# Weighted values of an attention stage with the values stationary, two heads in two halves of the array

## What was changed

The exponentials are divided by their row sums before they are turned: VectorE takes the reciprocal of a step's row sums and multiplies the exponentials by it, in place. The copy of the turned probabilities moves from VectorE to ScalarE, and they are kept for three heads. For the weighted values, the values of a head (128 keys x 64) are now stationary and the turned probabilities move, 128 columns for the prompt and 256 for the sample; two heads of a pair go to the lower and upper 64 columns of the array, once per pair and not per step. The result comes out feature-major and is copied into `mT`, so that the turning of `o_tok` goes. The gated projection goes into another tile, `gated_a`, and is copied into `mT` at the start of VectorE's part in a later block.

```diff
                     def turn_probs(i):
-                        pe.wait_ge(*read(("s", i)))
+                        pe.wait_ge(*following(pe, "shared_out"))
                         out = rotating(("pt", i))
...
-                    def weigh_values(i):
...
-                        ins = matmuls(pe, ps[:, B_PV + t, c:c + V_A],
-                                      [(probsT[:, i % 2, P * k:P * k + P], v_a[:, k0 + k, h, :]) for k in range(k1 - k0)])
...
+                    def weigh_values(j):
+                        out = claim(pe, ("pv", j), B_PV + j % N_PV)
+                        for h in (2 * j, 2 * j + 1):
+                            for t in range(NT):
+                                pe.wait_ge(*read(("pt", NT * h + t)))
+                        for c in range(2):
+                            h = 2 * j + c
+                            pe.matmul(out[V_A * c:V_A * c + V_A, 0:P], v_a[:, 0, h, :], probsT[:, h % 3, 0:P], start=True, stop=True)
+                        for k in range(NKT - 1):
+                            for c in range(2):
+                                h = 2 * j + c
+                                ins = pe.matmul(out[V_A * c:V_A * c + V_A, P:T], v_a[:, 1 + k, h, :],
+                                                probsT[:, h % 3, P + 2 * P * k:P + 2 * P * (k + 1)],
+                                                start=(k == 0), stop=(k == NKT - 2))
+                        ins.then_inc(*makes(("pv", j)))
...
-                        if i >= 1:
-                            weigh_values(i - 1)
+                        if i >= 1 and i % (2 * NT) == 0:
+                            weigh_values(i // (2 * NT) - 1)
...
                 @block.scalar
+                    def turned(i):
...
+                        act.activation(out, src, ACT.Copy).then_inc(*reads(("pt", i)))
...
+                        if j >= 0:
+                            turned(j)
...
                 @block.vector
-                    def turned(i):
...
+                    def share_out(i):
+                        dve.wait_ge(*read(("s", i)))
+                        r = rsum[:, t, h:h + 1]
                         dve.reciprocal(r, r).then_inc(*counts("dve_step"))
                         dve.wait_ge(*counted("dve_step"))
+                        dve.tensor_scalar(probs[:, i % 3, 0:n], probs[:, i % 3, 0:n], r, None, ALU.mult
+                                          ).then_inc(*counts("shared_out"))
+                    def heads_out(j):
+                        dve.wait_ge(*made(("pv", j)))
+                        dve.tensor_copy(mT[:, j, :], bank(("pv", j))[:, 0:T]).then_inc(*reads(("pv", j)))
...
-                        if 0 <= j < len(STEPS):
-                            turned(j)
-                        if j >= 2:
-                            h, t = STEPS[j - 2]
-                            if h % 8 == 7:
-                                heads_out(t, h // 8)
+                        if 0 <= j + AHEAD - 1 < len(STEPS):
+                            share_out(j + AHEAD - 1)
+                        if j >= 1 and (j - 1) % (2 * NT) == 0:
+                            heads_out((j - 1) // (2 * NT) - 1) if j > 1 else None
...
-                    to_features(pe, "oa", o_tok)
+                    feature_major(pe, W_AO[0], ("ao", 0), mT)
                     modulation_features_pe(pe, ADA_FIRST + 1, rows_a[:, 1, :])
-                    project_pe(pe, W_AO, "ao", oT, "oa", lambda: modulation_pe(pe, ADA_FIRST + 2))
+                    modulation_pe(pe, ADA_FIRST + 2)
+                    feature_major(pe, W_AO[1], ("ao", 1), mT)
...
-                        dve.tensor_tensor(mT[:, d, :], s[:, 0:T], gT[d], ALU.mult).then_inc(*reads(((key, i), j)))
+                        dve.tensor_tensor(gated_a[:, d, :], s[:, 0:T], gT[d], ALU.mult).then_inc(*reads(((key, i), j)))
...
+                    dve.tensor_copy(mT[:, :, :], gated_a).then_inc(*counts("dve_step"))
+                    dve.wait_ge(*counted("dve_step"))
```

More of the change, by code:

```diff
@@ L129, in trunk_kernel @@
             "yoff_ready", "y_ready", "merged_ready", "chosen_ready", "iota_in", "sums_ready", "cleared", "starts_ready", "picked", "tokens_in", "hidden_ready", "moe_ready", "stored",
-            "sil_ready", "slots_ready", "rows_ready", "order_ready",
+            "sil_ready", "slots_ready", "rows_ready", "shared_out", "order_ready",
             "act_step", "dve_step", "pool_step")
@@ L562, in trunk_kernel @@
         sq2 = m_flat[:, 1536:1536 + KVL // P * T].rearrange("p (a b) -> p a b", b=T)
-        o_tok = m_flat.rearrange("p (t d) -> p t d", d=D)
         head_qT = carve(20992, 2, T)
@@ L566, in trunk_kernel @@
         probs = carve(22784, 3, T)
-        probsT = carve(23936, 2, T)
-        nmax = carve(24704, 4)
-        rsum = carve(24720, NT, H_A)
+        probsT = carve(23936, 3, P + 3 * 2 * P)
+        nmax = rstd[:, 0:4]
+        rsum = rstd[:, 16:16 + NT * H_A].rearrange("p (t h) -> p t h", h=H_A)
         rows_a = carve(24768, 2, 512)
         gT = [carve(T * k, T) for k in range(KD)]
-        oT = carve(4608, KD, T)
+        gated_a = carve(4608, KD, T)
         with nc.Fori(0, DEPTH) as l:
@@ L813, in trunk_kernel @@
             AHEAD = 2
-            B_PV, N_ROT = 5, 5
+            B_PV, N_ROT, N_PV = 5, 5, 3
             with nc.Block() as block:
@@ L852, in turn_probs @@
                         ins.then_inc(*makes(("pt", i)))
-                    def weigh_values(i):
[L855 to L860, removed]
-                        ins = matmuls(pe, ps[:, B_PV + t, c:c + V_A],
-                                      [(probsT[:, i % 2, P * k:P * k + P], v_a[:, k0 + k, h, :]) for k in range(k1 - k0)])
-                        if h % 8 == 7:
-                            ins.then_inc(*makes(("pv", t, h // 8)))
+                    def weigh_values(j):
[13 more added lines that the diff above has]
+                        ins.then_inc(*makes(("pv", j)))
                     head(0)
@@ L883, in queries @@
                         act.wait_ge(*read(("qT", h)))
+                    def turned(i):
+                        h, t = STEPS[i]
+                        n = KEYS[t][1] - KEYS[t][0]
+                        act.wait_ge(*made(("pt", i)))
+                        if t == 0 and h >= 3:
+                            act.wait_ge(*made(("pv", (h - 3) // 2)))
+                        if t == 0:
+                            out = probsT[:, h % 3, 0:P]
+                            src = bank(("pt", i))[:, 0:P]
+                        else:
+                            out = probsT[:, h % 3, P:].rearrange("p (k q) -> p k q", q=2 * P)[:, :, P * (t - 1):P * t]
+                            src = quad(bank(("pt", i))[:, 0:T])
+                        act.activation(out, src, ACT.Copy).then_inc(*reads(("pt", i)))
                     queries(0)
@@ L908, in keys @@
                         dve.wait_ge(*read(("kT", h)))
-                    def turned(i):
+                    def share_out(i):
                         h, t = STEPS[i]
                         n = P * (KEYS[t][1] - KEYS[t][0])
[L913 to L920, removed]
+                        dve.wait_ge(*read(("s", i)))
+                        r = rsum[:, t, h:h + 1]
                         dve.reciprocal(r, r).then_inc(*counts("dve_step"))
                         dve.wait_ge(*counted("dve_step"))
-                        dve.tensor_tensor(o_tok[:, t, 512 * g:512 * g + 512].rearrange("p (h d) -> p h d", d=V_A),
-                                          s, over(r, V_A), ALU.mult).then_inc(*reads(("pv", t, g)))
-                        dve.wait_ge(*read(("pv", t, g)))
+                        dve.tensor_scalar(probs[:, i % 3, 0:n], probs[:, i % 3, 0:n], r, None, ALU.mult
[3 more added lines that the diff above has]
+                        dve.tensor_copy(mT[:, j, :], bank(("pv", j))[:, 0:T]).then_inc(*reads(("pv", j)))
+                        dve.wait_ge(*read(("pv", j)))
                     keys(0)
@@ L969, in _, with between @@
                     modulation_rows_dve(dve, ADA_FIRST + 1, rows_a[:, 1, :])
[L970 to L973, removed]
+                    def between():
+                        modulation_dve(dve, ADA_FIRST + 1)
+                        modulation_rows_dve(dve, ADA_FIRST + 2, rows_a[:, 0, :])
+                    gated_sum(dve, "ao", "ga", gT, True, between)
                     modulation_dve(dve, ADA_FIRST + 2)
```

## The program it belongs to

```python
def attend(q, k, v):
    ...
    def one_block(qblk):
        s = jnp.einsum('bqhd,bkhd->bhqk', qblk, k).astype(jnp.float32) * scale
        p = jax.nn.softmax(s, axis=-1).astype(v.dtype)
        return jnp.einsum('bhqk,bkhd->bqhd', p, v)
    ...
o_a = attend(q, k, v).reshape(Bsz, L, A_HEADS * A_V) @ P['a_wo'][l]
...
merged = g[:, :, 0] * o_a + g[:, :, 1] * o_b + g[:, :, 2] * o_c
```

## Where the time went without the edit

| what | value |
|---|---|
| time, median of 3 runs (lowest to highest) | 2680.12 us (2678.34 to 2687.14) |
| the profiled execution's own time | 2675.81 us |
| its span in the trace | 2674.0 us |
| TensorE matmul busy, whole span | 2372.3 us (89%) |
| VectorE busy | 898.0 us (34%) |
| ScalarE busy | 503.7 us (19%) |
| mean granted TensorE clock | 0.933 |
| first layer, 290 to 310 us (attention): TensorE, VectorE, ScalarE busy in 20 us | 20.00, 14.35, 9.50 us |

### Profiler output for the unedited kernel

How to read it: one execution, slowest core, us unless ns; L and a number is a source line. 1 busy time by engine, 2 the same in 40 slices (tenths; PEclk the granted TensorE clock), 3 DMA queues, 4 the chain that set the end, 5 groups by cost and what they waited for, 6 DMA issues and landing times. The chain is left out here.

```text
span 2674.0 us, 35976 instructions
## 1 busy us (share of the span) xinstructions
PE 2372.3 (89%) x15000; PEld 1474.5 (55%) x15000; DVE 898.0 (34%) x1540; ACT 503.7 (19%) x924; POOL 96.5 (4%) x64
## 2 busy tenths in 40 slices
PE   6999999989989988987479999999898999799873
PEld 3545754754577555555345466547545765555542
DVE  2245512541558223110212554125306582321002
ACT  2132301310133021000020332023002230210000
POOL 0000000100021000000000000001000210000000
PEclk8999999999989988998789999999999899799886
DMA  7232043213411215999552210431143012179993
GB/s 251 81 113 77 1 154 114 79 47 131 147 37 48 95 38 214 403 417 421 220 203 87 97 63 13 177 110 48 63 157 135 20 55 76 37 284 413 419 420 124
DMA packets 142422, 407.07 MB, mean 152 GB/s; under 512 B 9446, under 2 KB 34534, under 8 KB 133544
## 3 DMA queue, kind: packets, MB, share of 16 engines
q1 hardware_dynamic: 128744, 388.37, 38.4%
q10 hardware_dynamic: 11776, 9.97, 1.1%
q0 software_dynamic: 1728, 6.29, 0.7%
HBM read 388.59 MB, written 16.02 MB: 151 GB/s over the span
## 5 line engine op out<-in xcount | busy, mean ns | idle before, releaser
L297 PE MATMUL ps<-hT,ring 128*128 128x384 f32 x1344 | 458.1, 501 | 27.2 <-ACT hT L418 12.1
L297 PEld LDWEIGHTS ps<-hT,ring 128*128 128x128 f32 x1344 | 260.8, 196 | 211.1 <-issue 38.1
L297 PE MATMUL ps<-ring,hT 128*128 128x512 f32 x768 | 335.0, 597 | 3.9 <-PEq L1239 3.9
L297 PE MATMUL ps<-arena,ring 128*128 128x384 f32 x768 | 249.6, 487 | 11.9 <-DVE arena L480 8.0
L297 PEld LDWEIGHTS ps<-ring,hT 128*128 128x128 f32 x768 | 146.7, 192 | 191.3 <-issue 190.3
L297 PEld LDWEIGHTS ps<-arena,ring 128*128 128x128 f32 x768 | 145.3, 190 | 114.2 <-issue 14.5
L1727 PE MATMUL ps<-ring,arena 128*32 128x256 f32 x2432 | 149.7, 410 | 30.8 <-DMA ring<-in_e_w 26.2
L1727 PE MATMUL ps<-arena 128*32 128x256 f32 x2432 | 142.4, 395 | 23.6 <-DMA arena<-in_e_w 23.6
L329 PE MATMUL ps<-cst,arena 128*128 128x128 f32 x472 | 81.9, 327 | 87.8 <-DVE arena L2003 33.8
L1727 PEld LDWEIGHTS ps<-ring,arena 128*32 128x32 f32 x2432 | 89.4, 118 | 87.5 <-issue 41.2
L329 PEld LDWEIGHTS ps<-cst,arena 128*128 128x128 f32 x472 | 66.4, 170 | 115.6 <-issue 43.7
(11 more groups left out here) (282 smaller groups left out, 2661.7 us busy)
## 6 DMA issues: line engine op xcount, KB each, us to landing
ring<-in_e_w SPq DMA_DIRECT2D x48, 2048.0 KB, 15.9
arena<-in_e_w SPq DMA_DIRECT2D x48, 2048.0 KB, 17.9
ring<-in_w_in SPq DMA_DIRECT2D x36, 2048.0 KB, 8.5
ring<-in_w_ada SPq DMA_DIRECT2D x24, 2048.0 KB, 8.1
ring<-in_a_wo SPq DMA_DIRECT2D x4, 2048.0 KB, 11.6
ring<-in_b_wo SPq DMA_DIRECT2D x4, 2048.0 KB, 8.3
ring<-in_c_wo SPq DMA_DIRECT2D x4, 2048.0 KB, 8.5
ring<-in_w_out SPq DMA_DIRECT2D x4, 2048.0 KB, 8.0
```

The costliest lines, as they stand in the source:

```text
L297: ins = pe.matmul(out, a, b, start=(i == 0), stop=(i == len(pairs) - 1))
```

## Timing with the edit

The edit hardly moved the run time (-0.27%).

The changed kernel takes 2672.59 us (median of 9 runs, 2667.7 to 2678.85), the kernel before 2680.8 us in the same comparison (2676.18 to 2687.14). The ratio is 0.9973, with a 95% interval of 0.996 to 0.9986: about 7 us faster, where 4 us slower was forecast. The profiled execution has a span of 2667.9 us against 2674.0 us.

The account below looks back on a forecast made before the run. The prediction took VectorE to set the pace of the changed attention stage. Its terms were 13 us slower there, 9 and 3 us gained by turn and tail, 3 us for the copy: +4 us, 2684 us, range 2664 to 2708.

Parts of the forecast that it names:

- The weighted values get cheaper on TensorE and take about 1.5 us a pair: Attention stage: the 16 matmuls of a pair take about 1.5 us, 0.75 us a head, against about 1.75 before.
- A head takes 5.0 us, since VectorE sets the pace: Attention stage: VectorE needs about 4.5 us a head, plus 1 us lost per pair: 5.0 us, 0.4 more than before.
- That makes 13 us for 32 heads, less 3 us at the tail: 10 us: Attention stage: 0.4 us more a head costs 13 us for 32 heads; a shorter tail gives back 3 us.
- The clock enters only as a risk of slower: Attention stage: half clock on TensorE for a quarter of it turns 4 us a head into 8; time about 2708 us.
- The turn's removal gives 9 us: Between modulation matmuls and projection: of 5.5 us about 1 stays, so 9 us are saved in two layers.
- The new copy costs about 3 us: Outside the attention stage: the new copy of the gated sum costs about 3 us.

## Afterwards

### Why the prediction was wrong

The forecast was 4 us slower; measured were some 7 us faster (0.9973, 0.996 to 0.9986). The time lies inside the range of 2664 to 2708 us, but on the other side of the kernel before.

**The main cause** is that the attention output comes out of the new matmuls feature-major and need no longer be turned. Before, TensorE reached the projection 5.5 us after the modulation matmuls, since it turned 24 blocks and then waited for VectorE's last copy; now it goes on at once. Per layer the stretch is 26.40 - 20.82 = 5.58 us shorter, of which 0.79 us returns behind it: 4.8 us a layer, 9.6 us in all. With the turn left out of the kernel before and its attention stage untouched, the same 4.80 us went in the second layer; with it put back into the changed kernel the time rose to 2692.4 us, 18 us above the changed kernel (4.8 us a layer are the turn, 1.7 us a layer a half clock behind it, and the rest lies in later stages and is not explained). The rest of the change, the new attention stage, gains nothing: at best it costs 0.9 us a layer (178.00 us against 177.12 us for the kernel before without its turn, from the load ahead of the stage to the state load).

Step by step:

- *The weighted values get cheaper on TensorE and take about 1.5 us a pair.* Right in kind: about 1.7 us a pair, half of before. The rate that the forecast named, 16 modulation matmuls of 512 columns in four groups in 1.92 us, gives 1.68 us for the 3584 columns of a pair (4 matmuls of 128 and 12 of 256, as the trace counts them) in two groups, not 1.5. In the trace 12 matmuls of 256 columns, alternating between the two halves, take 1.49 us, 0.124 us each, while one of 384 columns on the whole array takes 0.327 us (64 in 20.91 us), so that 256 would take some 0.22 by proportion: the halves overlap. The Trainium skill, TensorEngine Tiling (Array Packing), Performance Considerations, proposes this: where the moving side has 64 columns, swap it with the stationary one and tile the columns in two. The Trainium skill, TensorEngine Tiling (Array Packing), Theoretical Speedup, gives up to two times for a dimension of 64 or fewer. The trace agrees: 0.22 against 0.124 us is a factor of 1.8.
- *A head takes 5.0 us, since VectorE sets the pace.* The size was right (4.98 us), the reason only in part. VectorE was estimated at 4.5 us a head; it is busy for 36.42 of 50 us, 3.6 us a head, so that it doesn't set the pace by being full. Its new work counts all the same. Without the reciprocals and scalings a pair took 9.22 instead of 9.96 us, and the whole stage 78.19 us instead of 84.80, where the kernel before took 81.03. That run takes away VectorE's work and the hand-over to VectorE at once, so it doesn't say which of the two held the stage. The Trainium skill, Perfetto Trace Analysis, Identifying the Most-Contended Engine, says to optimize first the engine with the highest occupancy. Among VectorE and ScalarE that is VectorE, with 73% against 69%, and the trace agrees as far as these 6.6 us a layer; but the steady pace without the new work, 4.61 us a head, is still that of the kernel before. What remains looks like a chain of hand-overs (scores, maximum, exponentials, turning) that stops when TensorE does something long in front of the next scores: with the weighted values in two pieces VectorE waited behind both, and a pair took 10.85 us. That is argued and not shown; which link sets the last 9.2 us stays open.
- *That makes 13 us for 32 heads, less 3 us at the tail: 10 us.* Too high: in the layer with whole clock the gate began 3.8 us later, counted from the start of the stage (84.80 against 81.03 us from its first transposes), 7.5 us in two layers. The tail was about right: TensorE stood still for 2.63 us at the end of the stage before and for 1.28 us after, 2.7 us in two layers. The pace was not: the steady 4.62 us a head was not the mean of the kernel before, and this went unread. Where that kernel divided the first eight heads in the middle of the stage, two heads took 287.79 - 276.99 = 10.80 us instead of 276.99 - 267.76 = 9.23:

```profile
267.76 0.93 PE L832 MATMUL ps<-cst,arena 128*96 128x128 f32 x7
...
276.99 0.93 PE L832 MATMUL ps<-cst,arena 128*96 128x128 f32 x7
...
287.79 0.93 PE L832 MATMUL ps<-cst,arena 128*96 128x128 f32 x7
```

- *The clock enters only as a risk of slower.* This is the step that failed most. In the kernel before the granted clock was 0.50 (1.2 GHz) at the start of the gate in both layers, behind 2.6 us of standstill, and it cost 2.9 us each time (23.97 us from the gate's first matmul to the modulation load, against 21.06). The gate's first matmul and a window of the kernel before, and then of the kernel after, all in the second layer:

```profile
1643.42 11.85 PE L297 MATMUL ps<-hT,ring 128*128 128x384 f32 x27 [2.64 <-PEq L815]
...
1646.00:1648.00 2.00, 2.00 (x4) 1.01 (x3) 0.00 (x0) 0.00 (x0) 0.00 (x0) 0.50 0.00 0
```

```profile
1645.49 9.91 PE L297 MATMUL ps<-hT,ring 128*128 128x384 f32 x30 [1.29 <-PEq L814]
...
1646.00:1648.00 2.00, 2.00 (x8) 1.21 (x7) 0.00 (x0) 0.59 (x1) 0.00 (x0) 1.00 0.00 0
```

  The changed kernel starts its gate at 1.00 in both layers, which returns 5.8 us that the sum didn't have; what makes the clock fall there is not shown. The forecast did price half clock inside the changed stage, at 24 us; it came there in one layer of the profiled execution, at 4.0 us.
- *The turn's removal gives 9 us.* Right, 9.6 us. *The new copy costs about 3 us.* Wrong: 0. The copy starts with the state load and lasts 1.76 us, beside running matmuls; from the state load to the second weight load behind it are 31.31 us in the kernel before (418.92 to 450.23) and 31.31 in the changed kernel (419.94 to 451.25).

With whole clock inside the stage the terms are +7.5 - 5.8 - 9.6 + 0 = -7.9 us. That it is near the measured -7 is partly chance. In the first layer of the profiled execution the clock fell inside the changed stage and cost 4.0 us (110.86 against 106.86), so that the two layers, from the load ahead of the stage to the state load, took 181.99 + 178.00 us against 181.93 + 181.92 before: 3.9 us less, of 6.1 us between the two spans. The remaining 2.2 us are the balance of stretches with the same code, of which one happened to be 4.8 us shorter in the first layer (61.6 us against 66.4 from the state load of the third branch to the next weight load; 61.6 to 66.4 in all traces). Of the forecast's wrong terms, the clock penalty that was already being paid is the largest, and alone it turns +4 into -2 us; the copy, which held nothing up, and the stage priced too high add 3 and 2.5 us.

### What to carry to other kernels

When a change moves data into another layout, look first at what the next stage no longer has to do: here that was worth 9.6 us, while the halved matmuls left the steady pace as it was even without the new division (4.61 against 4.62 us a head). Price what the layout puts in front of the next step: the division ahead of the turning, with its hand-over, cost 6.6 us a layer. Read the granted clock at the start of the stage behind the change too, since the kernel before may be paying there. And check a steady pace against the whole stage before it is multiplied out.

### What the runs showed of the hardware

The half clock comes and goes with identical code. In the changed attention stage, where TensorE stands still for 1.70 us near the start, it fell to 0.50 there and again towards the end in one layer of the changed kernel, in one of two with the turn put back, and in both with the stage's last copy done four times. In the first two kernels such a layer took 110.8 us against 106.8 us, 4.0 us more. The kernel before showed none inside its stage, though it too stands still for 1.2 us near the start. Behind 2.6 us of standstill at the gate, the kernel before lost 2.9 us in both layers, and with only the turn left out it lost 1.4 us in one layer. With the last divisions of the stage replaced by small copies it stood still for 0.96 us and still lost 1.7 us in both. The Trainium skill, TensorE: Matmul & The Clock Gate, A second HAM failure mode, describes short idle times between groups of matmuls that make the clock swing between its two levels. The first layer of the changed kernel agrees in part (granted 0.76 from 242 to 256 us). The same stretch of the second layer doesn't (1.00 from 1564 to 1578 us), nor does the steady stage from 256 to 306 us, where TensorE is idle for 5.5 of 50 us and stays at 1.00.
